# The order of the expert bodies in a two-layer decoder with 64 routed experts

## What was changed

The bodies come in the order A B A B A B A B A B A A B A A B: nine of A and seven of B, as before. A stage is A with the B behind it, or A alone; the loop over the middle bodies runs twice. The last body is B. The three pieces of the first overflow block are loaded ahead of the last B body, and its products run behind the last A body. The list of overflow blocks is made in the stage of the shared expert. The second norm of a layer works in `bufA` and no longer in `z`. TensorE's order in a stage changes with it.

```diff
+KINDS = "ABABABABABAABAAB"
 A_GROUPS = [("gu", "A0"), ("xgL", "A1"), ("xgH", "A1"), ("turn", "A0"), ("gu", "A1"), ("y", "A0", 0), ("y", "A0", 1),
             ("turn", "A1"), ("xgL", "next"), ("xgH", "next"), ("y", "A1", 0), ("y", "A1", 1)]
-BA_GROUPS = [("g", "B"), ("u", "B"), ("xgL", "A0"), ("xgH", "A0"), ("turn", "B"), ("hot", "B"), ("y", "B", 0), ("y", "B", 1), ("gu", "A0"),
...
+AB_GROUPS = A_GROUPS[:8] + [("xgL", "B"), ("xgH", "B"), ("y", "A1", 0), ("y", "A1", 1), ("g", "B"), ("u", "B"),
+                            ("xgL", "next"), ("xgH", "next"), ("turn", "B"), ("hot", "B"), ("y", "B", 0), ("y", "B", 1)]
...
-STAGES = {"first": FIRST_GROUPS, "second": A_GROUPS, "third": BA_GROUPS, "shared": SHARED_GROUPS, "loop": BA_GROUPS, "last": BA_GROUPS}
+STAGES = {"first": FIRST_GROUPS, "second": AB_GROUPS, "shared": SHARED_GROUPS, "loop": AB_GROUPS, "alone": A_GROUPS, "pair": AB_GROUPS,
+          "alone again": A_GROUPS, "last": LAST_GROUPS}
+def body_piece(layer, body):
+
+    return PIECE_LOOP[layer] + body * LOOP_PIECES + (3 if body == N_BODIES - 1 else 0)
...
                 for body in range(1, 7):
-                    load_body("BA"[body % 2] if body > 1 else "A", 4 * (body - 1), lambda j: wait_slot(n0 + body * LOOP_PIECES + j))
+                    load_next(body)
                 with sp.Fori(0, N_LOOP) as i:
                     st = stage(layer, "loop", i)
-                    load_body("A", i * 8 + 24, lambda j: wait_read_by(st, PIECE_GROUP["B"][j]))
-                    load_body("B", i * 8 + 28, lambda j: wait_read_by(st, PIECE_GROUP["A"][j]))
-                load_body("A", 8 * N_BA, lambda j: wait_slot(n0 + (N_BODIES - 1) * LOOP_PIECES + j))
+                    load_body("B", i * 8 + 24, lambda j: wait_read_by(st, PIECE_GROUP["A"][j]))
+                    load_body("A", i * 8 + 28, lambda j: wait_read_by(st, PIECE_GROUP["B"][j]))
+                for body in range(7 + 2 * N_LOOP, N_BODIES - 1):
+                    load_next(body)
                 for j in range(3):
                     wait_slot(PIECE_OV[layer] + j)
...
+                load_next(N_BODIES - 1)
                 n0 = PIECE_PLE[layer]
...
+                    def last_scatter():
+                        for half in range(2):
+                            pe.wait_ge(sem("y_split"), layer * HALVES + 2 * st.unit("B") + half + 1)
+                        for t in range(NT):
+                            for half in range(2):
+                                c = slice(half * 512, (half + 1) * 512)
+                                for part in (high(y_pair[0][:, c]), high(y_rest[0][:, c]), y_low[0][:, c]):
+                                    last = mm(acc[:, t, c], hot_T[:, 0, t * P:(t + 1) * P], part, start=False, stop=True, skip_group_check=True)
+                            last.then_inc(sem("over_done"), 1)
...
                     turn_of("A1")
-                    gather_of("next", HOT["A0" if name == "first" else "B"])
-                    down_of("A1")
-                    if name == "first":
-                        pe.wait_ge(sem("sh_silu"), layer + 1)
-                    scatter_of("A0")
-                    if name == "last":
-                        over_gate_up()
-                    scatter_of("A1")
...
+                    elif name != "last":
+                        gather_of("B", HOT["B"])
+                        if name == "shared":
+                            shared_up(st)
+                        down_of("A1")
+                        if name == "first":
+                            pe.wait_ge(sem("sh_silu"), layer + 1)
+                        scatter_of("A0")
+                        if name == "shared":
+                            shared_down(st)
+                        gate_up_of_four()
+                        gather_of("next", HOT["A0"])
+                        turn_of("B")
+                        down_of("B")
+                        scatter_of("A1")
+                        scatter_of("B")
+                    else:
+                        over_gather(st)
+                        down_of("A1")
+                        scatter_of("A0")
+                        over_gate_up(st)
+                        gather_of("B", HOT["B"])
+                        over_turn(st)
+                        scatter_of("A1")
+                        over_down(st)
+                        gate_up_of_four()
+                        over_scatter()
+                        turn_of("B")
+                        down_of("B")
+                        embedding(0)
+                        embedding(1)
+                        last_scatter()
...
-                    if name == "last":
+                    if name == "shared":
                         list_more(layer)
```

More of the change, by code:

```diff
@@ L71, in tail_groups @@
     before = [("xT", 0), ("xT", 1), "pT", "logits", ("xT", 2), ("xT", 3), "rank", "xgL", "xgH", "by_rank"]
-    after = [("ov", n) for n in ("gu", "turn", "y")] + [("pw", q) for q in range(4)]
+    after = [("pw", q) for q in range(4)]
     return [(layer, g) for g in before], [(layer, g) for g in after]
@@ L98 @@
 NPAIR = NH // 2
+KINDS = "ABABABABABAABAAB"
 A_GROUPS = [("gu", "A0"), ("xgL", "A1"), ("xgH", "A1"), ("turn", "A0"), ("gu", "A1"), ("y", "A0", 0), ("y", "A0", 1),
             ("turn", "A1"), ("xgL", "next"), ("xgH", "next"), ("y", "A1", 0), ("y", "A1", 1)]
-BA_GROUPS = [("g", "B"), ("u", "B"), ("xgL", "A0"), ("xgH", "A0"), ("turn", "B"), ("hot", "B"), ("y", "B", 0), ("y", "B", 1), ("gu", "A0"),
[L106 to L109, removed]
-N_BODIES = NE // EPB
[L111 to L116, removed]
+AB_GROUPS = A_GROUPS[:8] + [("xgL", "B"), ("xgH", "B"), ("y", "A1", 0), ("y", "A1", 1), ("g", "B"), ("u", "B"),
+                            ("xgL", "next"), ("xgH", "next"), ("turn", "B"), ("hot", "B"), ("y", "B", 0), ("y", "B", 1)]
+FIRST_GROUPS = AB_GROUPS[:1] + [("tab", "T")] + AB_GROUPS[1:3] + [("tab", "S")] + AB_GROUPS[3:]
+SHARED_GROUPS = AB_GROUPS[:10] + [("sh", "up")] + AB_GROUPS[10:]
+LAST_GROUPS = A_GROUPS[:8] + [("xgL", "over"), ("xgH", "over"), ("y", "A1", 0), ("y", "A1", 1), ("ov", "gu"), ("xgL", "B"), ("xgH", "B"),
+                              ("ov", "turn"), ("ov", "y"), ("g", "B"), ("u", "B"), ("turn", "B"), ("hot", "B"), ("y", "B", 0), ("y", "B", 1)]
+N_BODIES = NE // EPB
+N_B = KINDS.count("B")
+N_A = N_BODIES - N_B
+N_LOOP = 2
+AB_USES = len(AB_GROUPS) // NB_WORK
+UNITS = 2 * N_A + N_B
+A_GATES = 2 * N_A
+HALVES = 2 * UNITS
 COL_OVER = NE
@@ L124 @@
     at0: int
+    next0: int
     i: object
@@ L132, in both @@
     def both(self):
-        return self.groups[0] == BA_GROUPS[0]
+        return ("g", "B") in self.groups
     def at(self, g):
@@ L141, in unit @@
     def unit(self, u):
-        return self.unit0 + (["B", "A0", "A1", "next"] if self.both else ["A0", "A1", "next"]).index(u)
+        return self.unit0 + (["A0", "A1", "B", "next"] if self.both else ["A0", "A1", "next"]).index(u)
     def a_gate(self, u):
@@ L149, in col @@
             return self.count(self.col0 + (8 if self.both else 4), 8)
-        return self.count(self.col0 + ({"B": 0, "A0": 4, "A1": 6} if self.both else {"A0": 0, "A1": 2})[u], 8)
-STAGES = {"first": FIRST_GROUPS, "second": A_GROUPS, "third": BA_GROUPS, "shared": SHARED_GROUPS, "loop": BA_GROUPS, "last": BA_GROUPS}
+        return self.count(self.col0 + {"A0": 0, "A1": 2, "B": 4}[u], 8)
+STAGES = {"first": FIRST_GROUPS, "second": AB_GROUPS, "shared": SHARED_GROUPS, "loop": AB_GROUPS, "alone": A_GROUPS, "pair": AB_GROUPS,
+          "alone again": A_GROUPS, "last": LAST_GROUPS}
+BEFORE_LOOP, BEHIND_LOOP = ("first", "second", "shared"), ("alone", "pair", "alone again", "last")
 STAGE_GROUPS = sum(len(g) * (N_LOOP if name == "loop" else 1) for name, g in STAGES.items())
 def stage(layer, name, i=None):
-    at, unit, a_gate, body, col = LOOP_AT[layer], 0, 0, 0, 0
+    at, unit, a_gate, body = LOOP_AT[layer], 0, 0, 0
+    next0 = AT[(layer, "xgL")]
     for n, groups in STAGES.items():
-        st = Stage(groups, at, i, unit, a_gate, body, col)
+        st = Stage(groups, at, next0, i, unit, a_gate, body, EPB * (body - 1))
         if n == name:
@@ L232 @@
     ROWS_BEFORE_LOOP.append(_rows)
-    for _name, _body, _kind in (("first", 0, "A"), ("second", 1, "A"), ("third", 2, "B"), ("third", 3, "A"), ("shared", 4, "B"), ("shared", 5, "A"),
-                                  ("last", N_BODIES - 2, "B"), ("last", N_BODIES - 1, "A")):
+    for _name, _body in (("first", 0), ("first", 1), ("second", 2), ("second", 3), ("shared", 4), ("shared", 5), ("alone", 10), ("pair", 11), ("pair", 12),
+                         ("alone again", 13), ("last", 14), ("last", 15)):
+        _kind = KINDS[_body]
         for _j, _g in enumerate(PIECE_GROUP[_kind]):
             _st = stage(_layer, _name)
-            USED[PIECE_LOOP[_layer] + _body * LOOP_PIECES + _j] = (("gate", _layer * A_GATES + _st.a_gate(_g[1]) + 1) if _g[0] == "gate"
```

(201 more changed lines are left out.)

57 lines of the change are left out of this document (24 added, 33 removed).

## What the kernel has to compute

```python
def moe_ffn(x, router_w, router_bias, w_gate, w_up, w_down, ws_gate, ws_up, ws_down):
    ...                                   # 256 tokens of 1024, 64 experts of width 256
    scores = jax.nn.sigmoid((xf @ router_w).astype(jnp.float32))
    ...                                   # 4 of 8 groups, then the 8 best experts of a token
    routed = routed_experts(xf, eidx, gw, w_gate, w_up, w_down)
    shared = swiglu(xf, ws_gate, ws_up, ws_down).astype(jnp.float32)
    return (routed + shared).astype(x.dtype).reshape(B, S, D)

for i in range(DEPTH):                    # DEPTH = 2: an mLSTM mixer, then sparse attention
    ...
    x = layer_norm(ALPHA * x + y, ln_g[i, 0], ln_b[i, 0])
    f = moe_ffn(x, router_w[i], ...)
    x = layer_norm(ALPHA * x + f, ln_g[i, 1], ln_b[i, 1])
    x = x + (jax.nn.sigmoid(x @ ple_gate_w[i]) * (p[i] @ ple_w[i])).astype(x.dtype)
```

## The kernel as it stood

| what | value |
|---|---|
| median of three runs | 1457.86 us (1457.75 to 1460.07) |
| the profiled execution | 1457.05 us, span 1455.2 us |
| TensorE busy | 1347.1 us (93%) |
| VectorE, ScalarE, GpSimd busy | 491.2, 246.3, 40.0 us |
| granted clock of TensorE, mean | 0.968 |
| read from HBM | 467.63 MB, 322 GB/s over the span |
| chain that ended last | PE 75%, DMA 17%, DVE 4% |

### One profiled run, no edit

One profiled execution on the slowest core, in us unless ns is written; L12 is line 12 of the kernel. 1 busy time (PEld: TensorE's weight loads), 2 busy tenths in 40 slices (PEclk: granted clock), 3 DMA queues, 4 the chain that ended last, 5 costly groups with the idle time before them and its releaser, 6 DMA issues.

```text
span 1455.2 us, 26334 instructions
## 1 busy us (share of the span) xinstructions
PE 1347.1 (93%) x10869; PEld 871.4 (60%) x10870; DVE 491.2 (34%) x1293; ACT 246.3 (17%) x494; POOL 40.0 (3%) x78
## 2 busy tenths in 40 slices
PE   8997999989998898999999999999999989989898
PEld 6785565646555554564588785665565554645543
DVE  3306543131331222415212554432223312224243
ACT  2211221110110110101131462111101101111111
POOL 1000000001000000000100040000000000000000
PEclk9998999999999999999999999999999999999999
DMA  9742469999999999999963105599999999999970
GB/s 327 279 145 94 173 271 375 389 421 417 414 420 422 422 422 421 422 420 324 274 162 117 58 6 203 229 379 382 420 420 419 420 422 422 422 422 423 421 293 29
DMA packets 98855, 469.95 MB, mean 323 GB/s; under 512 B 24224, under 2 KB 42864, under 8 KB 45904
## 3 DMA queue, kind: packets, MB, share of 16 engines
q1 hardware_dynamic: 94832, 453.08, 77.9%
q0 software_dynamic: 3936, 15.63, 3.5%
HBM read 467.63 MB, written 1.05 MB: 322 GB/s over the span
## 4 chain that ended last, share of the span: by engine, by line
PE 75%; DMA 17%; DVE 4%; ACT 1%; SPq 1%; issue 1%; POOL 0%; DVEq 0%
PE work L1139 19%; DMA ring<-in_exp_w_up 14%; PE work L1172 10%; PE acc L1190 9%; PE work L1126 8%; PE work L801 6%; PE work L810 5%; PE acc L1413 4%; PE acc L836 4%; DMA ring<-in_exp_w_down 3%; PE work L1018 1%; PE work L1100 1%; PE acc L1110 1%; SPq L639 1%; PE acc L1038 1%
## 5 line engine op out<-in xcount | busy, mean ns | idle before, releaser
L1139 PE MATMUL work<-ring,z 128*64 128x256 f32 (+1 forms) x4096 | 381.9, 405 | 55.3 <-DMA ring<-in_exp_w_up 47.1
L1139 PEld LDWEIGHTS work<-ring,z 128*64 128x64 f32 (+1 forms) x4096 | 238.8, 132 | 194.0 <-issue 99.9
L1172 PE MATMUL work<-ring,hid 128*64 128x512 f32 (+1 forms) x1024 | 181.6, 595 | 11.2 <-DMA ring<-in_exp_w_down 6.5
L1126 PE MATMUL work<-onehot,bufC 128*128 128x128 bf16 x1664 | 157.5, 226 | 0.0
L1126 PEld LDWEIGHTS work<-onehot,bufC 128*128 128x128 bf16 x1664 | 137.8, 147 | 12.5 <-issue 12.2
L1126 PE MATMUL work<-onehot,bufA 128*128 128x128 bf16 x832 | 119.2, 225 | 0.0
L1172 PEld LDWEIGHTS work<-ring,hid 128*64 128x64 f32 (+1 forms) x1024 | 55.5, 125 | 100.5 <-issue 91.5
L2107 DVE TENSOR_TENSOR silu<-silu,work 128x256 f32<-128x256 f32 x36 | 15.2, 421 | 241.0 <-ACT silu L1590 241.0
L1190 PE MATMUL acc<-bufB,hot_T 128*128 128x512 bf16 x272 | 91.7, 380 | 0.0
L1126 PEld LDWEIGHTS work<-onehot,bufA 128*128 128x128 bf16 x832 | 86.4, 146 | 0.0
L801 PE MATMUL work<-xT,ring 128*128 128x256 f32 x384 | 85.2, 385 | 0.1
(11 more groups left out here) (369 smaller groups left out, 1289.9 us busy)
## 6 DMA issues: line engine op xcount, KB each, us to landing
ring<-in_exp_w_gate SPq DMA_DIRECT2D x130, 1024.0 KB, 17.3
ring<-in_exp_w_up SPq DMA_DIRECT2D x130, 1024.0 KB, 19.4
ring<-in_exp_w_down SPq DMA_DIRECT2D x130, 1024.0 KB, 20.3
ring<-in_mlstm_w_in SPq DMA_DIRECT2D x12, 1024.0 KB, 12.4
ring<-in_ple_gate_w SPq DMA_DIRECT2D x8, 1024.0 KB, 21.1
ring<-in_nsa_w_in SPq DMA_DIRECT2D x6, 1024.0 KB, 8.7
ring<-in_mlstm_w_out SPq DMA_DIRECT2D x4, 1024.0 KB, 12.5
ring<-in_nsa_w_in SPq DMA_DIRECT2D x16, 256.0 KB, 5.1
```

The lines of the kernel that those rows point to most:

```text
L1126: ins = mm(dst, x_part[s][:, t, k::KD], onehot[:, hot, t, 0:n_slots], start=(s == 0 and t == 0), stop=(s == 2 and t == NT - 1))
L1139: last = mm(ps[slots, col:col + FF], xg[:, k, slots], wk, start=(k == 0), stop=(k == KD - 1))
L1172: ins = mm(banks[half][b * size:(b + 1) * size, :], turned[:, c:c + size], wk, start=(k == 0), stop=(k == 1))
```

## Expected

It took the kernel as bound by the expert weights' transfers at 422 GB/s in stages pairing both kinds of body. Gains of 2 x (5.5 + 7.5) = 26 us, less 2 for late slots, made 24 us: 1434 us, range 1423 to 1446.

## Timing with the edit

New time over old: 0.984, so faster.

The changed kernel takes 1435.74 us (1433.15 to 1436.26), against 1458.27 us for the kernel before in all its runs: a ratio of 0.984, interval 0.9823 to 0.9857. It is faster by 22.5 us. The forecast was 1434 us, with 1423 to 1446 as the range.

What follows compares the result with a forecast made beforehand.

Steps and rivals of the forecast that it cites:

- The start: First bodies of a layer's expert part: B second cuts lost transfer time from 6.6 to about 1 us, gaining about 5.5.
- The 2 us set aside: Shared expert's early stage and A following A twice: TensorE gets behind, slots come late, 2 us off the gain.
- The strongest way to slower: Shared stage and A-A pairs: slots free so late that transfers stop 15 us a layer, giving 1462 us; slower 0.04.
- The end: Behind a layer's last expert landing: norm after about 9 us where it was 16.5, gain about 7.5 us a layer.
- the down product: Last B body's down, behind the last landing: 3.6 us of the about 9 us before the norm.
- Both together: Start and end of the expert part, both layers: 2 x (5.5 + 7.5) = 26 us, less 2 us, 24 us.

## Looking back

### Why the prediction was right, and which of its terms were off

**The main cause.** In the expert part the weights' transfers set the pace, at 420 to 422 GB/s, and the change brings the kernel nearer to them at both ends of that part. An A body takes TensorE 33.7 us and the transfers 29.8, so every A that follows an A puts TensorE behind. The kernel before had A A at the start, where the ring was full and the slots came free too slowly, and it had an A body's and then the overflow block's products behind the last landing. Of the 21.5 us between the two profiled executions, 18.0 lie in the two layers' expert parts, and three steps lead there:

- The pair A A moved from the start to four bodies ahead of the end, the end otherwise as in the kernel before: 1444.9 us (from 1457.7, so 12.9 us less). Only 7.5 of these lie in the expert parts, the other 5.4 in stretches without an expert body.
- Then the overflow block moved ahead of the last B body: 1438.9 us (6.0 less; 7.3 in the expert parts).
- Then B as the last body, which is the changed kernel: 1435.7 us (3.1 less; 3.2 in the expert parts).

With a pair A A put back to the start, the end as changed, the kernel took 1444.6 us, 8.9 more.

**The start.** The forecast was that 6.6 us of transfer time are lost from 222 to 278 us and that about 1 us would stay, 5.5 us gained in a layer. The windows show 1.2 us left, so this was right, mechanism and size: when the 85th of a layer's 195 pieces lands, the changed kernel is 5.4 us (layer 0) and 6.2 us (layer 1) ahead of the kernel before. But at the last piece only 2.6 and 3.5 us of it are left.

**The 2 us set aside** for both layers stood for slots that come free late in the shared expert's stage and the A A pairs. What was lost behind the start is 2.8 and 2.7 us, so this term was too small, and late slots are not what the rows show: the transfers kept 420 GB/s from 278 to 330 us, and from 510 to 620 and 1230 to 1350 us, where the pairs are, the busy share of the DMA engines is 1.01, at 420 GB/s (before 422). Half of the loss, 1.4 and 1.9 us, falls between the landings of the 133rd and the 181st piece. In all orders with a pair ahead of the last two bodies it is there (1.4 to 2.5 us), in the two without one it isn't (0.4 us at most). These orders also have more stages written out behind the loop, and in that stretch 9 to 12 packets of instructions are loaded against 1 or 2. Whether the code or the pair costs the time stays open, as do the causes of the rest. The strongest way to slower, stops of 15 us a layer, didn't come. That the place of a pair matters was right all the same: with the pair as the last two bodies the kernel took 1452.5 us, with the pair four bodies earlier 1444.9, and 4.7 us of this difference lie in the expert parts.

**The end.** The forecast was a norm 16.5 us behind the last landing before and 9 us after, 7.5 us gained in a layer. In layer 1 it was 16.5 us and is 10.7 us; the gain is 6.0 and 5.8 us. The term that was mis-sized is the down product: it was put at 3.6 us and took 5.34, because TensorE had just waited 3.83 us for the piece and the granted clock of 1380 to 1390 us was 0.83, so part of it ran at the lower level of 1.2 GHz. These 1.7 us are what the gain of layer 1 lacks. (The Trainium skill, "TensorE: Matmul & The Clock Gate", What's actually happening, has these two levels, the lower for an array that has been idle; the trace agrees, 5.34 us behind the wait against 3.64 in an earlier body.)

**Both together.** Forecast 12 us a layer with the set-aside, measured 8.6 and 9.3.

**What was not in the sum.** 3.1 us came between the layers, where no expert body runs. In the kernel before TensorE's granted clock was 0.68 from 717 to 729 us, at the hand-over to the second mixer; in the changed kernel the same work, from 705 us on, had 1.00. Before, then after:

```profile
717.00:729.00 12.00, 10.28 (x54) 8.99 (x53) 2.33 (x5) 2.40 (x5) 4.35 (x4) 0.68 1.06 333
```

```profile
705.00:717.00 12.00, 10.17 (x61) 7.61 (x60) 2.33 (x5) 2.40 (x5) 4.34 (x4) 1.00 1.05 362
```

The stretch was 224.3 to 228.3 us long in the other five orders, 230.7 before; TensorE had the lower clock for 3.4 us of it in the shortest and for 17.0 in the longest. So this is not a gain of the order of bodies as such, and it hid part of the miss: 18.0 us in the two layers' expert parts were measured where 24 were forecast, and 1434 came within 2 us of the measured 1435.7 by that help.

### What to carry to other kernels

Compare, for each kind of block, the time of its transfers with its time on the engine that uses them: blocks that are longer on the engine belong next to blocks that are shorter, and neither the start, where the ring is full (8.9 us here), nor the end (7.6 us, 4.7 of them in the expert parts) is a place for two long ones in a row. At the end, the work still open behind the last landing counts; moving a side chain ahead of it pays only while the engine has waiting time there (6.0 us here with a B body to hide it in, nothing behind two A bodies). And a sum whose total is right can still have terms that are too large: the stretches between marks that both traces have show it.

### What the runs showed of the hardware that was not expected

The granted clock carries the time of stretches that a change doesn't touch: the 3 us between the layers, and the last down product at 5.34 us instead of 3.64 after a wait of 3.83 us. A kernel that is brought to wait for its very last piece pays for the wait again in the products behind it, 1.7 us in each layer here: layer 0 shows 5.34 us at 662.60 too. With A as the last body and the overflow block ahead of it, the last down products waited for no piece and took 3.65 us.

Instructions that are loaded while the weights stream may cost transfer time: the changed kernel loads 109 packets of them (queues 8 and 14 of the page) and the kernel before 87, and where 9 to 12 fell into one stretch of 48 pieces, that stretch lost 1.4 to 2.5 us against the kernel before. The A A pairs stand in the same stretch, so this isn't shown apart from them.
